# c spread by TensorE, a new order of the first loads, VectorE scaling the second tile, and earlier norms in the mixers of a hybrid decoder layer

### Which function is being tuned?

```python
def rms_norm(x, w):
    xf = x.astype(jnp.float32)
    y = xf * lax.rsqrt(jnp.mean(xf * xf, axis=-1, keepdims=True) + EPS)
    return (y * w.astype(jnp.float32)).astype(x.dtype)

def modulate(h, shift, scale):
    return h * (1 + scale[:, None, :]) + shift[:, None, :]

    c_act = jax.nn.silu(c)
        mod = c_act @ ada_w[l] + ada_b[l]
        (sh1, sc1, g1, sh2, sc2, g2, sh3, sc3, g3) = jnp.split(mod, N_MOD, axis=-1)
        h = modulate(rms_norm(x, norm_ffn1[l]), sh1, sc1)
        x = x + g1[:, None, :] * (0.5 * swiglu(h, ffn1_w13[l], ffn1_w2[l]))
        h = modulate(rms_norm(x, norm_mix[l]), sh2, sc2)
        proj = h @ w_in[l]
        q, k, v, g, u, a_r, a_p = jnp.split(proj, split_pts, axis=-1)
        ...
        ret = head_group_norm(retention_chunkwise(qh, kh, vh), ret_gn_w[l]).astype(x.dtype)
        y_r = (jax.nn.silu(g) * ret) @ w_ret_branch[l]
        y_p = causal_multiscale_pool(u, pool_lin[l], pool_scale[l]) @ w_pool_branch[l]
        merged = jax.nn.sigmoid(a_r) * y_r + jax.nn.sigmoid(a_p) * y_p
        x = x + g2[:, None, :] * (merged @ w_out[l])
        h = modulate(rms_norm(x, norm_ffn2[l]), sh3, sc3)
        x = x + g3[:, None, :] * (0.5 * swiglu(h, ffn2_w13[l], ffn2_w2[l]))
    return rms_norm(x, norm_final)
```

### What does the change do?

The broadcast load of c over 128 partitions becomes a load of one row, which TensorE spreads by four matmuls with a row of ones; ScalarE's silu then reads PSUM. SyncE's first loads are reordered: six conditioning blocks, x, the vectors, three blocks, the constants, seven blocks. The second tile's first norm is multiplied by its scale on VectorE (`scaled`), which was done for the first tile alone, and no longer by GpSimd. In the mixer the norm's sum, root and affines come earlier in their engines' orders, with one affine after each value eviction where there were two, and a projection goes between `k_tokens` and `scores`.

```diff
--- before.py
+++ after.py
@@ -191,6 +191,8 @@
     sa2 = [ar(75776, (512,), F32), ar(77824, (512,), F32)]
     cb = ar(79872, (2, D), F32)
     cb_flat = ar(79872, (2 * D,), F32)
+    c_row = ar(63488, (2 * D,), F32)[0:1, :]
+    one_row = ar(71680, (128,), F32)[0:1, :]
     junk = [sb(73728, (D,), BF16), sb(75776, (D,), BF16)]
     adab = [sb(49152, (D,), F32), sb(53248, (D,), F32)] + [ar(4096 * i, (D,), F32) for i in range(4)]
     wrf = sb(49152, (16, 128), F32)
@@ -231,7 +233,9 @@
     free = [sem(f"bank_free{i}") for i in range(8)]
     s_const = sem("const_loaded")
     s_id = sem("ident_ready")
-    s_cact = sem("c_ready")
+    s_crow = sem("c_row_loaded")
+    s_ones = sem("row_of_ones")
+    s_vecs = sem("vectors_loaded")
     s_mods = sem("mod_scales")
     s_ada = [sem(f"ada_buffer{i}") for i in range(6)]
     s_ad = sem("ada_product")
@@ -583,9 +587,9 @@
                         m = e.matmul(psf(f), lhsT=h[:, dc, c * 128:(c + 1) * 128], rhs=w[:, dc, :],
                                      start=dc == 0, stop=dc == 7)
                     m.then_inc(full, 1)
+                    if nb == 1 and c == 0:
+                        norm_sum(late_norms("M", t)[0])
                 done_with(t, "in", 4 + nb, f)
-                if nb == 1:
-                    norm_sum(late_norms("M", t)[0])
                 if nb == 2:
                     k_tokens(0, None)
                     scores(0, None)
@@ -604,8 +608,9 @@
                     state_add(c, hd)
                 if c < 3:
                     k_tokens(c + 1, "high")
+                project(*next(fill), bank="high")
+                if c < 3:
                     scores(c + 1, "high")
-                project(*next(fill), bank="high")
                 if c:
                     heads_transposed(c - 1, 0, "high")
                     heads_transposed(c - 1, 1, "high")
@@ -652,8 +657,14 @@
                     m.then_inc(full, 1)
                 done_with(t, "o", blk, f)
 
+        e.wait_ge(s_crow, 16)
+        e.wait_ge(s_ones, 1)
+        for i in range(4):
+            f = begin("c", i)
+            e.matmul(psf(f), lhsT=one_row, rhs=c_row[:, 512 * i:512 * i + 512], start=True, stop=True).then_inc(full, 1)
+        e.wait_ge(s_id, 1)
+        norm_sum((0, 0))
         e.wait_ge(s_id, 2)
-        norm_sum((0, 0))
         for kind, t in stages:
             if kind == "J":
                 ffn_pair(t)
@@ -787,14 +798,16 @@
             e.wait_ge(s_fo, 8 * nth_final[t, 3] + dc + 1)
             e.dma_start(out=out_d[t][:, dc, :], in_=ofin[:, dc, :]).then_inc(s_out, 16)
 
-        for o, i in ((cb_flat, c_d.partition_broadcast(128)), (cst, cst_d), (vecT, vecs_d)):
-            e.dma_start(out=o, in_=i).then_inc(s_const, 16)
-        for j in range(4):
+        e.dma_start(out=c_row, in_=c_d).then_inc(s_crow, 16)
+        for j in range(6):
             ada_load(j)
         for half in range(2):
             x_load((0, 0), half)
-        for j in range(4, 16):
+        e.dma_start(out=vecT, in_=vecs_d).then_inc(s_vecs, 16)
+        for j in range(6, 16):
             ada_load(j)
+            if j == 8:
+                e.dma_start(out=cst, in_=cst_d).then_inc(s_const, 16)
         ring_load()
         for half in range(2):
             x_load((1, 0), half)
@@ -842,8 +855,8 @@
         def affine(j, dc):
             t, n = j
             e.wait_ge(s_xn, 8 * nth_norm[j] + dc + 1)
-            if j == (0, 0):
-                e.activation(out=hT[0][:, dc, :], in_=normed_at(j, dc), func=AF.Identity, scale=1.0,
+            if job[j] < 2:
+                e.activation(out=hT[t][:, dc, :], in_=normed_at(j, dc), func=AF.Identity, scale=1.0,
                              bias=shift(0, 0, dc)).then_inc(s_h, 1)
                 return
             e.activation(out=hT[t % 2][:, dc, :], in_=normed_at(j, dc), func=AF.Identity, scale=Asc[:, n, t // NT, dc:dc + 1],
@@ -935,13 +948,13 @@
                 nb, c = i // 4, i % 4
                 e.wait_ge(full, f.full)
                 e.copy(out=v_tok[:, c, nb * 512:(nb + 1) * 512], in_=psf(f)).then_inc(free[f.bank], 1)
-                if i == 8:
+                if i == 6:
                     root(late)
-                if i >= 12:
-                    if late == (0, 2) and i == 12:
+                if i >= 9:
+                    if late == (0, 2) and i == 9:
                         e.wait_ge(s_mods, 5)
-                    affine(late, 2 * i - 24)
-                    affine(late, 2 * i - 23)
+                    affine(late, i - 9)
+            affine(late, 7)
 
             def gate(i):
                 f = ps["g", t, i]
@@ -994,8 +1007,11 @@
                     fill(c, i)
             for i in range(8):
                 sigmoid("ap", sig_ap, i)
-        e.wait_ge(s_const, 48)
-        e.activation(out=cb_flat, in_=cb_flat, func=AF.Silu, bias=0.0, scale=1.0).then_inc(s_cact, 1)
+        for i in range(4):
+            f = ps["c", i]
+            e.wait_ge(full, f.full)
+            e.activation(out=cb_flat[:, 512 * i:512 * i + 512], in_=psf(f), func=AF.Silu, bias=0.0, scale=1.0).then_inc(
+                free[f.bank], 1)
         for dc in range(8):
             square_next((0, 0), dc)
         root((0, 0))
@@ -1031,6 +1047,13 @@
             e.wait_ge(free[f.bank], f.free)
             e.reciprocal(out=rsd, in_=rsd).then_inc(s_rsd, 1)
 
+        def scaled(j):
+
+            e.wait_ge(s_rsd, job[j] + 1)
+            for dc in range(8):
+                e.scalar_tensor_tensor(out=normed_at(j, dc), in0=xT[j[0]][:, dc, :], scalar=Asc[:, 0, 0, dc:dc + 1],
+                                       in1=rsd, op0=ALU.mult, op1=ALU.mult).then_inc(s_xn, 1)
+
         def final(j, dc):
             if dc == 0:
                 e.wait_ge(s_rsd, job[j] + 1)
@@ -1043,6 +1066,10 @@
             buf = ada_buffer[j]
             e.wait_ge(s_ada[buf], 16 * (ada_use[j] + 1))
             for b in range(BPC):
+                if j == 0:
+                    for i in (2 * b, 2 * b + 1):
+                        f = ps["c", i]
+                        e.wait_ge(free[f.bank], f.free)
                 n = 2 * j + b
                 if n >= 2:
                     e.wait_ge(s_ad, n - 1)
@@ -1052,6 +1079,8 @@
                 return
             i, n = j // 8, j // 24
             e.wait_ge(s_ad, 2 * j + 2)
+            if j == 7:
+                e.wait_ge(s_vecs, 16)
             e.tensor_tensor(out=modT[:, :, 8 * i:8 * i + 8], in0=modR[:, :, 8 * i:8 * i + 8],
                             in1=vecT[:, 8 * i:8 * i + 8].unsqueeze(1).broadcast_to([128, 2, 8]),
                             op=ALU.add).then_inc(s_ms, 1)
@@ -1113,6 +1142,7 @@
                     product(2 * p + j, 0, s, sa2[step % 2], hid2[j][s])
                     if p == 0 and step == 1:
                         recip((1, 0))
+                        scaled((1, 0))
                     if 20 <= step < 28:
                         add_square(late[0], step - 20)
                     if step == 34:
@@ -1307,20 +1337,16 @@
                 e.scalar_tensor_tensor(out=x[:, ds, :], in0=psf(f), scalar=Gsc[:, 1, b, ds:ds + 1], in1=x[:, ds, :],
                                        op0=ALU.mult, op1=ALU.add).then_inc(free[f.bank], 1)
 
-        e.wait_ge(s_const, 48)
-        e.tensor_copy(out=identb, in_=cst[:, C_ID:C_ID + 128]).then_inc(s_id, 1)
+        e.memset(one_row, 1.0).then_inc(s_ones, 1)
         e.memset(onesb, 1.0 / D).then_inc(s_id, 1)
-        e.wait_ge(s_cact, 1)
         for j in range(16):
             ada(j)
-            if j == 7:
+            if j == 10:
                 recip((0, 0))
-        for dc in range(8):
-            if dc == 0:
-                e.wait_ge(s_mods, 1)
-                e.wait_ge(s_rsd, 1)
-            e.scalar_tensor_tensor(out=normed_at((0, 0), dc), in0=xT[0][:, dc, :], scalar=Asc[:, 0, 0, dc:dc + 1], in1=rsd,
-                                   op0=ALU.mult, op1=ALU.mult).then_inc(s_xn, 1)
+                e.wait_ge(s_const, 16)
+                e.tensor_copy(out=identb, in_=cst[:, C_ID:C_ID + 128]).then_inc(s_id, 1)
+        e.wait_ge(s_mods, 1)
+        scaled((0, 0))
         for kind, t in stages:
             if kind == "J":
                 ffn_pair(t)
@@ -1437,7 +1463,6 @@
         e.wait_ge(s_ad, 2 * 10)
         conv(w13_d[0], s13[0], "w13_0", range(2, 11))
         conv(w2_d[0], s2[0], "w2_0", range(8))
-        normed((1, 0))
         for kind, t in stages:
             if kind == "M":
                 mixer(t)
```

### What does the profiler show before the change?

The page is one execution under the profiler, slowest core; times in us unless marked ns, Lnnn a source line. Parts: engine busy times, 40 slices in busy tenths (PEclk is TensorE's granted clock), DMA queues, the critical chain, the costliest instruction groups (busy, mean ns, idle before and its releaser), DMA issues.

```text
span 3614.2 us, 49331 instructions; the slowest of 8 cores (3606.4 to 3614.2 us)
## 1 busy us (share of the span) xinstructions
PE 3493.2 (97%) x16805; PEld 1602.9 (44%) x16805; DVE 1677.4 (46%) x2490; ACT 1049.8 (29%) x1594; POOL 645.4 (18%) x537
## 2 busy tenths in 40 slices
PE   2999999999999999999999999999999999999998
PEld 0444444444444444444444444444444444444443
DVE  5332463563246564655456455555533333333332
ACT  2221221312134051423415052341502222322331
POOL 1111020110132212223222222322201001110110
PEclk9999999999999999999999999999999999999999
DMA  9998979984563737556463734645254554555543
GB/s 228 198 177 210 196 197 225 178 258 165 169 208 120 227 105 216 163 157 198 126 218 101 225 136 153 199 131 206 111 198 148 189 201 164 197 194 188 204 158 131
DMA packets 135631, 647.97 MB, mean 179 GB/s; under 512 B 12000, under 2 KB 22368, under 8 KB 84064
## 3 DMA queue, kind: packets, MB, share of 16 engines
q1 hardware_dynamic: 104624, 588.73, 49.5%
q0 software_dynamic: 30768, 56.10, 12.0%
HBM read 644.26 MB, written 112.20 MB: 209 GB/s over the span
## 4 chain that ended last, share of the span: by engine, by line
PE 89%; DMA 4%; issue 2%; ACT 2%; DVE 1%; POOL 1%; SPq 0%; DVEq 0%; ACTq 0%; POOLq 0%
PE ps L436 31%; PE ps L511 20%; PE ps L445 16%; PE ps L626 6%; PE ps L583 5%; DMA arena<-ada_w 3%; PE ps L639 3%; PE ps L650 3%; PE ps L550 1%; PE ps L561 1%; POOL arena L1357 1%; PE ps L545 1%; PE ps L570 1%; DMA arena<-x 1%; ACT arena L979 1%
## 5 line engine op out<-in xcount | busy, mean ns | idle before, releaser
L436 PE MATMUL ps<-arena 128*128 128x512 bf16 x5632 | 1229.3, 381 | 44.4 <-DMA arena<-s 36.7
L436 PEld LDWEIGHTS ps<-arena 128*128 128x128 bf16 x5632 | 552.6, 98 | 717.3 <-issue 59.2
L511 PE MATMUL ps<-arena 128*128 128x512 bf16 x3584 | 807.4, 379 | 9.9 <-DVE arena L1228 4.1
L445 PE MATMUL ps<-arena 128*128 128x512 bf16 x2816 | 612.0, 379 | 0.0
L1090 DVE TENSOR_TENSOR arena<-arena,ps 128x512 bf16<-128x512 f32 x352 | 240.4, 685 | 714.4 <-PE ps L436 646.9
L511 PEld LDWEIGHTS ps<-arena 128*128 128x128 bf16 x3584 | 346.7, 98 | 423.4 <-issue 19.4
L1357 POOL TENSOR_TENSOR arena<-arena 128x512 f32<-128x512 f32 x184 | 250.1, 1385 | 1374.1 <-DVE arena L1032 1155.1
L858 ACT ACTIVATE arena<-ps 128x512 f32<-128x512 f32 x352 | 210.0, 597 | 832.6 <-PE ps L436 801.2
L445 PEld LDWEIGHTS ps<-arena 128*128 128x128 bf16 x2816 | 275.4, 98 | 332.3
L823 ACT ACTIVATE arena<-arena 128x512 f32<-128x512 f32 (+1 forms) x256 | 156.5, 625 | 853.7 <-DMA arena<-x_between 514.2
L1096 DVE SCALAR_TENSOR_TENSOR arena<-ps,arena 128x512 f32<-128x512 f32 x128 | 95.2, 744 | 329.2 <-PE ps L445 329.2
(11 more groups left out here) (81 smaller groups left out, 2308.1 us busy)
## 6 DMA issues: line engine op xcount, KB each, us to landing
arena<-s_in SPq DMA_DIRECT2D x144, 1024.0 KB, 5.8
arena<-s SPq DMA_DIRECT2D x132, 1024.0 KB, 6.2
arena<-s SPq DMA_DIRECT2D x96, 704.0 KB, 4.4
arena<-ada_w SPq DMA_DIRECT2D x72, 512.0 KB, 13.4
x_between<-arena SPq DMA_DIRECT2D x32, 1024.0 KB, 10.5
arena<-x_between SPq DMA_DIRECT2D x32, 1024.0 KB, 10.4
arena<-s_r SPq DMA_DIRECT2D x32, 1024.0 KB, 7.7
s<-ffn_w POOLq DMA_DIRECT2D x22, 1024.0 KB, 21.2
```

Source lines behind the costliest of these rows:

```text
L436: i = e.matmul(psf(f), lhsT=w[:, dc, c0:c0 + 128], rhs=hT[t % 2][:, dc, :], start=dc == 0, stop=dc == 7)
L445: i = e.matmul(psf(f), lhsT=w[:, s, :], rhs=hidden(s), start=s == 0, stop=s == NS - 1)
L511: m = e.matmul(psf(f), lhsT=held[name][:, dc, i % 4 * 128:(i % 4 + 1) * 128], rhs=h[:, dc, :], start=dc == 0, stop=dc == 7)
```

### How fast was the old version?

| | before |
|---|---|
| time, median of 3 runs | 3622.24 us (3620.01 to 3622.65) |
| the profiled execution's own time | 3615.6 us |
| its span (slowest core) | 3614.2 us |
| TensorE busy | 3493.2 us, 97% |
| VectorE, ScalarE, GpSimd busy | 46%, 29%, 18% |
| TensorE busy in 0 to 104 us | 29.01 of 104 us |
| TensorE busy in 104 to 200 us | 96.00 of 96 us |
| TensorE busy in 1458 to 2500 us (in the mixers) | 1024.16 of 1042 us |
| DMA share in 0 to 104 us, rate | 0.98, 221 GB/s |

### What happened to the run time?

The edit hardly moved the run time (-0.42%).

The changed kernel takes 3607.35 us against 3623.14 us of before (medians); the ratio is 0.9958, with a 95% interval of 0.9945 to 0.9972. It is 15.8 us faster, inside the forecast range and less than the forecast 22 us. Without the three longest executions of each kernel the medians are 3606.12 and 3622.24 us, 16.1 us apart.

A forecast was written before the change was run, and what follows sets the result against it. The prediction saw time to regain in the opening, where TensorE has almost nothing to do, and in TensorE's waits in the mixers' value stage: 3622 - 13 - 9 = 3600 us, range 3590 to 3613.

The forecast's parts named there:

- 13 us less from the opening: Opening: 9.5 us less VectorE waiting, plus TensorE's 3.6 us of waits for the shifted tile ended, put at -13 us.
- Mixers, "some 9 us": Value stage of the eight mixers: earlier sum and root, one affine per eviction, end waits of 7.4 and most of 3.2 us.
- The exchange of scores and a projection "gains nothing": Mixers: the projection takes the same bank in the rotation, so the 7.1 us of waiting merely change lines.
- Opening, VectorE starts early and gets back 9.5 us: Opening: VectorE starts several us earlier and gets back 8 to 11, call it 9.5, of 26 us of waiting.
- this competition: Opening: the conversion released after block 4 competes with the load of the seventh conditioning block; no separate size given.
- The second tile's chain moves forward: Opening: second x tile (27.44 us to land), reciprocal and GpSimd's multiplies (9.85 us) move forward as a whole.
- the 3.6 us of waits for the affines: Opening: VectorE taking the scaling from GpSimd ends TensorE's waits for the shifted tile, 3.6 us.

### Why was the prediction right and wrong?

The prediction said 3600 us: 13 us less from the opening (the work ahead of the first tiles) and 9 less from the mixers. The kernel went from 3623.14 to 3607.35 us, 15.8 less. The direction is right and the split is wrong. That the time still came inside the range is partly luck: the opening gave some 10 us less than its term, and some 4 us more from the mixers made up for a part of that.

The main cause of the gain is the mixers. With the mixer's changes alone the kernel took 3603.9 us against 3616.2 on the same chip, 12.3 us less; with the opening's changes alone it took 3614.34, 1.9 less, with an interval that holds zero. Counting only executions at full granted clock the two are 13.4 and 2.6 us less, and together they are about the whole gain.

- *Mixers, "some 9 us": right in mechanism, undersized.* The norm's sum, root and affines, moved forward, end TensorE's wait for the last value evictions: 7.4 us and 2.4 of 3.2 us are gone, 9.8 us in all. With the mixer's changes alone the mixers took 1653.7 us in place of 1667.5. On one core the stretch fell by 14.0 us: 9.7 us less standing still (28.2 to 18.6) and 4.3 us less busy time of TensorE (1639.56 to 1635.24) for the same matmuls. The term counted the waits and nothing else. Of the 4.3 us, 1.7 are clock: the longest of the waits, 2.82 us in the fifth mixer, was followed by a granted clock of 0.50, at which twelve matmuls took 4.62 us in place of 2.92. Most of the rest can be put down to fewer stops (the rows of waits count 47 before and 36 after): eight matmuls behind a stop take 1.89 us, 48 in a stream 10.52, or eight in 1.75, so some 0.15 us a stop. That estimate gives 1.7 us and leaves about 1 us open.
- *The exchange of scores and a projection "gains nothing": nearly right.* The 7.1 us behind the gates' eviction moved to the projection's line, since it takes the same bank. Undone in the changed kernel, the time didn't change (0.9958 both), though the mixers took 1.5 us more.
- *Opening, VectorE starts early and gets back 9.5 us: wrong.* It did start early, at 7.81 us in place of 19.26. But the seventh conditioning block now lies behind x, and the conversion of the second weight block, released by the fifth product, came forward with it from 38.3 to 25.1 us and took its share of the DMA. VectorE waited 11.5 us for the seventh block and 18.2 in all, where it had waited 10.8, and the last product of the sixteen blocks ended at 69.1 in place of 67.3 us. The prediction named this competition and still counted on 9.5 us. With that conversion held back the wait for the block was 7.4 us in place of 12.9, so the competition cost 5.5 us, and the rest is put down to x ahead of the block. The Trainium skill, page "DMA: Bandwidth & Descriptors", section "Queues, rings and completion order", says that each DMA engine takes turns between the queues that have work, packet by packet. This trace agrees as to the sharing: from 26 to 38 us the conversions took 45.2% of the engines' time and SyncE's loads 54.0%, and with the conversion held back the loads had 99.2%; that the turns go by packets no run here shows.
- *The second tile's chain moves forward: right, but smaller, and not kept.* TensorE's unbroken run began at 97.98 in place of 103.19 us on one core, and 6.4 us earlier on average over four. VectorE in place of GpSimd did not end the 3.6 us of waits for the affines, 2.6 are left: the affines on ScalarE, 0.68 us each, and VectorE's products ahead of them, 0.67 us each, now go at the same pace, and TensorE still needs one affine for each matmul.
- *What the sum left out: the first pair of tiles can go no faster than its weights land, and the DMA engines were full.* Their share was 0.98 in the first 104 us of before and 1.01 from there to 200 us, and the prediction has no term for it. The block of weights for which TensorE now stops near 184 us landed at 186.4 us before (mean of eight cores), just in time, and lands at 184.2 us after (mean of four); started 6.4 us earlier, TensorE stops for it, 3.0 to 4.9 us. When its run was made to start still earlier, at 92.8 in place of 96.3 us, by holding a conversion back, the block landed no earlier (181.7 against 179.9 us), and the stop was 7.64 in place of 0.35 us. It is not the wait for the bf16 copies: with that wait taken out, on the same chip, this load was issued 17.5 us earlier and landed 2.3 us earlier, and the mixers began 1.7 us earlier. In that state 4.8 of 8.0 us of earlier start were still there when the mixers began, while the changed kernel itself, on four cores, began them 2.4 us later than before. Of the other 3 us, 1.2 are a stop for the next weight matrix and 0.9 come with later conditioning blocks; the rest is open. By this account the opening can keep about the DMA time that it saves: SyncE's queue moved 1.05 MB less (588.73 to 587.68), which at 221 GB/s is 4.8 us, an estimate that no run tested by itself; on one chip the load landed at 180.0 us with the opening's changes and at 185.8 without.
- *A side effect that the prediction didn't price: four PSUM banks.* Spreading c takes four banks of the rotation, and this shifts the banks of all later operations against those that the mixer names outright. That costs 1.5 us in the changed kernel (1655.1 us of mixers, 1653.6 with the rotation moved on by four). With the opening's changes alone the mixers took 3.0 us more than before; part of that is a wait of 1.9 us that falls to 0.4 when the rotation is moved in the changed kernel, but in that run it was not moved, so that it is the banks is argued there, not shown.

Between the changed kernel's profiled execution (8.3 to 11.8 us shorter spans) and its median (15.8 us) some us stay unexplained. The load in question landed at 180 us on one chip and at 184 in this execution, and the stop there varied from 0.3 to 4.9 us. So at the start of the mixers the opening was worth anything from nothing to 5 us (with the scores put back they began at 1005.0 us, with the mixer's changes alone, on the same chip, at 1010.0), by how the DMA falls out.

### What carries over to other kernels?

A gain at the start is kept only as far as the next thing that arrives on its own schedule: read when the streamed data land and how busy the DMA engines are, not only whether the engine waits for them now. With the DMA engines full, a load issued 17.5 us earlier landed 2.3 us earlier. When a transfer is released by progress on an engine, speeding that engine moves the transfer too; ask what it then runs beside. A few buffers taken from a rotation ahead of everything shift who shares a buffer with whom much later; put the turn back where it was.

### What did the runs show of the hardware?

A short stop cost more than its length, because TensorE's granted clock fell with it: in the mixers of before after a stop of 2.82 us (0.50 from 1909 to 1912 us), and in the first pair of the changed kernel. In the stretch 184 to 199 us, core 7, before and after (columns: length; busy time and count of PE, PEld, DVE, ACT, POOL; granted clock, DMA share, GB/s):

```profile
184.00:199.00 15.00, 15.00 (x72) 6.75 (x70) 5.99 (x10) 3.05 (x6) 0.00 (x0) 1.00 1.01 199
```

```profile
184.00:199.00 15.00, 14.80 (x55) 6.08 (x56) 4.45 (x8) 1.79 (x3) 0.00 (x0) 0.79 0.99 181
...
187.00:190.00 3.00, 3.00 (x8) 1.03 (x7) 0.00 (x0) 0.60 (x1) 0.00 (x0) 0.50 1.06 145
```

At 1.00 TensorE made 72 matmuls, at a mean of 0.79, with 0.50 (1.2 GHz) from 187 to 190 us, it made 55. It had stood still for 3.01 us, and the 48 matmuls after that took 13.45 us where the same 48 took 10.52 at a granted clock of 1.00 (2.4 GHz) in the run with the scores put back; the stop of 3.01 us cost 5.9 us.

A load issued earlier landed hardly earlier while the DMA engines were full: issued at 145.5 in place of 163.0 us it landed at 180.6 in place of 182.9 (means of six cores, same chip, the first without the wait for conversions).

The converting queue takes much of the engines' time for the bytes counted. DMA of the changed kernel, core 7, 100 to 184 us (packets, MB, share of 16 engines' time):

```profile
q0 software_dynamic: 2607, 5.18, 52.3%
q1 hardware_dynamic: 1794, 11.28, 48.7%
```

The conversions have 31% of the bytes (5.18 of 16.46 MB) and half of the engines' time. A block of 1024 KB in bf16 is read from 2 MB of f32, so a part of this may be bytes that the row leaves out; no run separates that.
